# Back projections that give rows of tokens: the stream between stages kept as rows and crossed in two blocks of 128 tokens

## The diff under test

The projections back of ffn, layer0 and layer1 (not that of the mixer) take the activations as the stationary operand, 128 tokens at a time, and the weights as the moving one, 512 columns wide. The result is rows: 128 tokens on the partitions, 1024 features in two banks. Block 0 of the tokens runs `LEAD` = 3 units of weights ahead of block 1. The norm is then one number per partition; the weights of the norm come as a row copied to all partitions (`gam`). The stream is `ht`, rows; it is made from `h` by 16 transposes in ffn, and each layer's input is made from it by 16 transposes. Each layer's first product is now the values `vc`, by blocks of tokens as well; `cq` follows as a plain group of tiles. The row of roots of the next norm comes by two matmuls of ones with a diagonal. The output is stored in four pieces of 256 KB. The strings of `WEAVE` for the three phases are new, and the branch products (`br`) of the layers stand in its line "d" in place of "p".

```diff
-            def out_tile(j, m):
-                ps = bank(out_banks[j][0], ("op", j, m))
-                dense(ps[:, 0:out_n[j]], out_xs(j), ("tile", ("op", j, m)))
...
+            def out_tokens(j, k, b):
...
+                a, c = a[:, k, half(b, 128)], c[:, k, half(b, 128)]
+                pe.wait_ge(("w.hi", u), ("w.lo", u), *evs)
+                for x in range(2):
+                    o = ps_of(("ot", j, b, x))[:, :]
+                    mm(o, a, whi[:, u % NSPL, half(x)], k == 0, False)
+                    mm(o, c, whi[:, u % NSPL, half(x)], False, False)
+                    t = mm(o, a, wlo[:, u % NSPL, half(x)], False, k == n - 1)
...
+            def turn_x(l, b, q):
+                turn(("xt", l, b, q), SD2, [ht[:, b, half(k, 128)] for k in (2 * q, 2 * q + 1)], [("ht", 1 + l, b, q // 2)])
...
+            def root_row(l):
+                ps = bank(SD2, ("rrow", l))
+                for b in range(2):
+                    pe.wait_ge(("rr.d", l, b), ("c.ones",))
+                    t = mm(ps[:, half(b, 128)], ones, diag[:, b, :], True, True)
...
+def across(j, pace):
...
+    for k in range(n):
+        back += pace.over(8)
+        back += [("ot", j, k, 0), ("ot", j, k, 1)] if k < n - LEAD else [("ot", j, k, 0)]
+    back += [("ot", j, k, 1) for k in range(n - LEAD, n)]
+    if j < 3:
+        for i in range(4):
+            back += pace.over(8)
+        back += [("vt", l, b, i) for b in range(2) for i in range(4)]
...
+            def norm_parts(j, b, i):      # ScalarE
...
+                act(tflat[:, half(i)], ps_of(("ot", j, b, i))[:, :], ACT.Square, acc=nsum[:, b, i:i + 1]).then_inc(
+                    *sc.says(("nq", j, b, i), frees=("ot", j, b, i)))
...
+            def norm_parts(j, b, i):      # VectorE
...
+                tt(pg[b][:, half(x)], ps_of(("ot", j, b, x))[:, :], grow[:, half(x)], MUL).then_inc(
+                    *d.says(("ng", j, b, x), frees=("ot", j, b, x)))
+            def norm_root(j, b, i):
+                if i == 0:
+                    d.wait_ge(("nq", j, b, 0), ("nq", j, b, 1))
+                    tt(nsum[:, b, 0:1], nsum[:, b, 0:1], nsum[:, b, 1:2], ADD).then_inc(*d.says(("nr.s", j, b)))
+                elif i == 2:
+                    d.wait_ge(("nr.r", j, b))
+                    e.reciprocal(nsum[:, b, 1:2], nsum[:, b, 0:1]).then_inc(*d.says(("nr.i", j, b)))
+            def stream(j, b, x):
...
+                stt(ht[:, b, half(x)], pg[b][:, half(x)], nsum[:, b, 1:2], ht[:, b, half(x)], MUL, ADD).then_inc(
+                    *d.says(("ht", j, b, x)))
```

More of the change, by code:

```diff
@@ L63 @@
 NRAW, NSPL, AHEAD = 5, 4, 3
+LEAD = 3
 MIXER = 35
@@ L68 @@
 PRE = ("mixpre", "ffnpre", "pre0", "pre1")
+PROJ = (0, 22, 8, 8)
 class Book:
@@ L146, in __init__ @@
     def __init__(self, units):
-        self.units, self.pos, self.cut = units, 0, 0
+        self.units, self.pos, self.cut, self.half = units, 0, 0, []
     def one(self):
@@ L222, in mixer_lines @@
     back = []
-    for step in out_steps(0, 8, pace):
+    for step in out_steps(8, pace):
         (splits if step[0] == "split" else back).append(step)
@@ L348, with out_steps @@
 }
-def out_steps(j, n, pace):
+def out_steps(n, pace):
     out = []
     for m in range(8):
-        out += pace.over(n) + [("op", j, m)]
-    return out + [("opend", j)]
+        out += pace.over(n) + [("op", m)]
+    return out + [("opend",)]
 def apart(steps):
     return [s for s in steps if s[0] != "split"], [s for s in steps if s[0] == "split"]
+def across(j, pace):
+    n, l = PROJ[j], j - 1
+    back = []
+    for k in range(n):
[6 more added lines that the diff above has]
+        back += [("vt", l, b, i) for b in range(2) for i in range(4)]
+    blocks = []
+    for b in range(2):
+        x = [("ns", j, b, i) for i in range(2)] + [("nr", j, b, i) for i in range(3)]
+        if j < 3:
+            x += [("hn", j, b, 0), ("xt", l, b, 0), ("xt", l, b, 1), ("xe", l, b, 0), ("xe", l, b, 1),
+                  ("hn", j, b, 1), ("xt", l, b, 2), ("xt", l, b, 3), ("xe", l, b, 2), ("xe", l, b, 3)]
+            x += [("hq", l, b, i) for i in range(3)]
+        else:
+            x += [("hn", j, b, 0), ("hn", j, b, 1)]
+        blocks.append(x)
+    last = [("rrow", l), ("vc.evac", l, 0), ("vc.evac", l, 1)] if j < 3 else []
+    return back, {"0": blocks[0], "1": blocks[1], "r": last, "b": [("gam", j), ("warm", j)]}
 def ffn_lines(pace):
@@ L376, in ffn_lines @@
         "v": [x for i in range(0, 44, 2) for x in (("ff.gelu", i), ("ff.gated", i), ("ff.parts", i))],
+        "q": [("ht", b, i) for b in range(2) for i in range(2)], **lines,
     }
@@ L398, in tokens @@
         return out
-    m = enter_steps(st, pace) + [("linit", l)]
-    m += tiles(3, "cq", "cq", 3) + pace.over(4) + [("kr", l)]
-    m += tiles(4, "qc", "qc") + tiles(4, "kc", "kc") + tokens("vc") + [("vc.evac", l, 0), ("vc.evac", l, 1)]
+    m = [("linit", l)] + tiles(3, "cq", "cq")
+    pace.half.append(pace.pos // 8)
+    m += pace.over(4, 2) + [("kr", l)]
+    m += tiles(4, "qc", "qc") + tiles(4, "kc", "kc")
     for k in range(4):
@@ L419, in layer_lines @@
             for half in range(2):
-                back += pace.over(4) + [("br", l, 2 * m2 + half, n)]
-    back += out_steps(2 + l, 8, pace)
+                m += pace.over(4) + [("br", l, 2 * m2 + half, n)]
     dense, splits = apart(m)
+    back, lines = across(2 + l, pace)
     back, more = apart(back)
@@ L425, in layer_lines @@
     return {
-        "d": [s for s in dense if s[0] != "res"], "w": splits + more, "p": back, "h": [s for s in dense if s[0] == "res"],
-        "t": [("la.kr", l), ("la.sq", l), ("la.rec", l), ("la.cut", l)],
+        "d": dense, "w": splits + more, "p": back, "t": [("la.kr", l), ("la.sq", l), ("la.rec", l), ("la.cut", l)],
         "a": [("ldma", l)] + [("la.bias", l, i) for i in range(4)],
@@ L432, in layer_lines @@
         + [x for b in range(2) for x in (("sgu.mm", l, b), ("sgu.y", l, b))],
-        "m": [("merge", l, k) for k in range(8)],
+        "m": [("merge", l, k) for k in range(8)], **lines,
     }
@@ L441, in whole_order, with program @@
     assert pace.pos == 8 * units and pace.cut == units, (pace.pos, pace.cut, units)
-    return phases, [("res", 4, k) for k in range(8)] + [("store",)]
-def program(nc, hT, ws, cols, c0, c1, m1, c3, m3, g3, lng, rel, out):
+    return phases, [("store",)], pace.half
+def program(nc, hT, ws, cols, c0, c1, m1, c3, m3, g3, lng, gam, rel, out):
     NU = ws.shape[0]
-    phases, end = whole_order(NU)
+    phases, end, half_units = whole_order(NU)
     def engine_order(lane, do):
@@ L610, in program @@
         hs = [[h[:, k, T - n:T] for k in range(8)] for n in NT]
-        mixed_of = (pcraw, mixed, zs, zs)
+        brel = h[:, :, :].rearrange("p k t -> p (k t)")[:, 0:2048].rearrange("p (a k) -> p a k", a=8)
+        pg = [Sab[b][:, :, :].rearrange("p a t -> p (a t)") for b in range(2)]
+        grow = qc[:, :, :].rearrange("p a t -> p (a t)")
+        diag = r2[:, 0:S2].rearrange("p (b q) -> p b q", b=2)
         def cfg(nm):
@@ L652, in y_parts, with y_tmp_free @@
             return [(w, nm, t) for t in range(4) for w in ("y.hi", "y.lo")]
+        def y_tmp_free(l):
+            return [(w, f"s{l}", t) for t in (2, 3) for w in ("y.hi", "y.lo")] + [("z.s", l, 0, m) for m in (2, 3)]
         def z_before(l, n, m):
@@ L669, in first_keys, with half @@
         def first_keys(st):
-            return [("C", j) if st == 0 else ("up", j) if st == 1 else ("cq", st - 2, j) for j in range(3)]
+            return [("up", j) if st else ("C", j) for j in range(3)]
+        def half(i, n=512):
+            return slice(n * i, n * i + n)
         def tensor(pe):
@@ L708, in xs_of @@
                 n = NT[st]
-                return [(xh[:, k, 0:n], xl[:, k, 0:n], [("x.hi", st, k), ("x.lo", st, k)]) for k in range(8)]
+                evs = [[(w, st, k) for w in ("x.hi", "x.lo")] if st < 2 else
+                       [(w, st, k, b) for b in range(2) for w in ("x.hi", "x.lo")] for k in range(8)]
+                return [(xh[:, k, 0:n], xl[:, k, 0:n], evs[k]) for k in range(8)]
             def enter(st, k):
@@ L737, in squares, with columns @@
                 t.then_inc(*pe.says(("sq.mm", st, k)))
[L739 to L742, removed]
+            def columns():
+                ps = bank(SD0, ("cols",))
+                pe.wait_ge(("rr.r", 0))
+                for b, (k0, kn) in enumerate(FB):
                     t = mm(ps[0:kn, b:b + 1], rr[0:1, k0:k0 + kn], ones[0:1, 0:1], True, True)
-                t.then_inc(*pe.says(("cols.mm", st)))
+                t.then_inc(*pe.says(("cols.mm",)))
             def tile(st, key, half):
@@ L1021, in out_tile @@
[L1021 to L1031 removed]
+            def out_tile(m):
+                evs = [[("oa.hi", m) for m in range(2)] + [("oa.lo", m) for m in range(2)]] * 2
+                evs += [[(w, g, m) for g in range(2) for m in range(2) for w in ("ob.hi", "ob.lo")]] * 4
```

(181 more changed lines are left out.)

200 lines of the change are left out of this document (93 added, 107 removed), and 4 rows, old and new, of the table _n.

## What the kernel has to compute

```python
        mixed = jnp.concatenate([oa, ob, oc], axis=-1) @ w_out[l]
        h = h + rms_norm(mixed, norm_mix_post[l])
        f = causal_dwconv(rms_norm(h, norm_ffn_pre[l]) @ ffn_up[l], ffn_conv[l])
        gate, val = jnp.split(f, 2, axis=-1)
        f = (jax.nn.gelu(gate, approximate=True) * val) @ ffn_down[l]
        h = h + rms_norm(f, norm_ffn_post[l])
...
    for l in range(DEPTH_2):
        xn = rmsnorm(x, pre_g[l])
        proj = xn @ w_in[l]
...
        merged = jnp.sum(gates * br, axis=2)
        x = x + rmsnorm(merged @ w_out[l], post_g[l])
    return x
```

## The kernel as it stood

| | |
|---|---|
| median of 3 runs | 1016.89 us (1013.02 to 1018.35) |
| profiled execution | 1017.91 us, its span 1016.2 us |
| PE busy | 953.3 us (94%), 8242 matmuls |
| PE weight load busy | 888.5 us (87%) |
| DVE busy | 722.0 us (71%) |
| ACT busy | 514.4 us (51%) |
| POOL busy | 256.3 us (25%) |
| DMA moved | 148.69 MB, mean 146 GB/s |
| chain that ended last | PE 86%, DVE 7%, issue 3%, ACT 2% |
| mean granted clock | 0.958 |

### One profiled run, no edit

The page is one execution under the profiler, slowest core; times in us unless marked ns, Lnnn a source line. Parts: engine busy times, 40 slices in busy tenths (PEclk is TensorE's granted clock), DMA queues, the critical chain, the costliest instruction groups (busy, mean ns, idle before and its releaser), DMA issues.

```text
span 1016.2 us, 20255 instructions
## 1 busy us (share of the span) xinstructions
PE 953.3 (94%) x8242; PEld 888.5 (87%) x8242; DVE 722.0 (71%) x1095; ACT 514.4 (51%) x912; POOL 256.3 (25%) x232
## 2 busy tenths in 40 slices
PE   5989998879989999989999999999699999999995
PEld 4877896779989999979899889999698998899995
DVE  6898684468888984487697754586777787655775
ACT  6534363446655554445665544544446564545441
POOL 3342502251222211134121310043341112300233
PEclk9989997798999999979999999999899999999998
DMA  8423220053546565554554434555446434445531
GB/s 305 135 90 106 78 85 3 1 166 104 187 129 193 168 192 191 187 201 142 174 164 140 154 123 138 178 192 179 138 173 192 160 107 138 140 160 186 185 126 42
DMA packets 41565, 148.69 MB, mean 146 GB/s; under 512 B 4608, under 2 KB 5888, under 8 KB 41216
## 3 DMA queue, kind: packets, MB, share of 16 engines
q1 hardware_dynamic: 39888, 141.54, 42.8%
q10 hardware_dynamic: 1584, 5.85, 1.5%
HBM read 146.32 MB, written 1.05 MB: 145 GB/s over the span
## 4 chain that ended last, share of the span: by engine, by line
PE 86%; DVE 7%; issue 3%; ACT 2%; POOL 1%; DMA 0%; ACTq 0%; SPq 0%; POOLq 0%; DVEq 0%
PE ps L679 84%; PE ps L974 2%; DVE h L1464 1%; DVE wlo L1464 1%; DVE r L1892 1%; DVE zs L1464 1%; DVE xl L1472 1%; ACT whi L1122 1%; DVE cv L1472 1%; DMA raw<-in_ws 0%; ACT L1122 0%; DVE rw_pe L1691 0%; POOL gts L2028 0%; POOL wlo L2028 0%; DVE pcraw L1464 0%
## 5 line engine op out<-in xcount | busy, mean ns | idle before, releaser
L679 PE MATMUL ps<-xh,whi 128*128 128x256 f32 (+3 forms) x1536 | 450.4, 293 | 33.9 <-ACT xh L1122 24.4
L679 PE MATMUL ps<-xl,whi 128*128 128x256 f32 (+3 forms) x1536 | 442.0, 288 | 7.4 <-DVE xl L1472 7.2
L679 PE MATMUL ps<-xh,wlo 128*128 128x256 f32 (+3 forms) x1536 | 440.9, 287 | 0.0
L1122 ACT ACTIVATE whi<-raw 128x1024 fp32r<-128x1024 f32 x263 | 277.9, 1058 | 321.5 <-PE ps L679 317.9
L1464 DVE TENSOR_TENSOR wlo<-raw,whi 128x1024 fp32r<-128x1024 f32 x255 | 326.3, 1286 | 139.9 <-ACT whi L1122 139.5
L679 PEld LDWEIGHTS ps<-xh,whi 128*128 128x128 f32 (+1 forms) x1536 | 297.6, 194 | 44.8 <-issue 38.0
L679 PEld LDWEIGHTS ps<-xl,whi 128*128 128x128 f32 (+1 forms) x1536 | 296.7, 193 | 10.0 <-DVE xl L1472 9.0
L679 PEld LDWEIGHTS ps<-xh,wlo 128*128 128x128 f32 (+1 forms) x1536 | 297.7, 194 | 0.0
L2028 POOL TENSOR_TENSOR tmp<-tmp 128x256 f32<-128x256 f32 (+2 forms) x40 | 39.9, 998 | 120.8 <-ACT tmp L1122 120.7
L2028 POOL TENSOR_TENSOR gts<-gts 128x256 f32<-128x256 f32 x32 | 31.2, 984 | 137.8 <-DVE gts L1472 137.2
L679 PE MATMUL ps<-yl,whi 128*128 128x256 f32 x232 | 65.1, 281 | 0.0
(11 more groups left out here) (329 smaller groups left out, 1415.3 us busy)
## 6 DMA issues: line engine op xcount, KB each, us to landing
raw<-in_ws SPq DMA_DIRECT2D x263, 512.0 KB, 3.4
brel<-in_rel ACTq DMA_DIRECT2D x2, 1024.0 KB, 11.1
mt<-in_m ACTq DMA_DIRECT2D x2, 576.0 KB, 4.5
h<-in_hT SPq DMA_DIRECT2D x4, 272.0 KB, 6.3
gts<-in_lng ACTq DMA_DIRECT2D x2, 512.0 KB, 7.7
out<-h SPq DMA_DIRECT2D x8, 128.0 KB, 2.0
gts<-in_g ACTq DMA_DIRECT2D x2, 448.0 KB, 8.2
k<-in_c SPq DMA_DIRECT2D x1, 890.0 KB, 11.2
```

What stands on the lines that cost most here:

```text
L679: return e.matmul(o, l, r, start=start, stop=stop, skip_group_check=True)
L1122: return e.activation(o, a, f, bias=bias, scale=scale, accum_out=acc)
```

## Forecast, written ahead of the run

TensorE was taken to bound the kernel, starving only where stages cross. Savings of 5 + 8.5 + 6.7 + 7, less 2, came to about 25 us, giving 991 us, between 978 and 1005 us.

## On the chip

Faster: a run takes 2.9% less time than it did.

The changed kernel takes 987.72 us (986.51 to 988.38, 4 runs) against 1017.62 us for the kernel before in the same comparison: 29.9 us less, ratio 0.9714 with a 95% interval of 0.9682 to 0.9746. The forecast was 991 us.

The account below looks back on a forecast made before the run.

Parts of the forecast that it names:

- the projections themselves: Projections back: not cheaper, 512 columns taking 0.23 us each, twice 0.116 us, with half as many issued.
- The crossings: Where one stage crosses into the next: TensorE gets the other block's matmuls during a norm, saving 5 and 8.5 us.
- The losses before: TensorE time lost in the old kernel's two stage crossings: about 8.3 us (430 to 440) and 11.5 us (714 to 733).
- what would remain: TensorE time still lost at each stage crossing after the change: about 3 us, transposes included.
- Block 0's chain: Squares, root, scaling and transposes at a crossing: about as long as block 1's 18 remaining matmuls, 4.2 us.
- The tail: End of the kernel: one chain of a few 512-wide operations and a store, 5.5 us instead of 12.2, saving 6.7 us.
- Projections that take their input tile by tile: Projections in all three phases can start before their last input is ready, saving an estimated 7 us.
- The 2 us set aside for the sixteen turns in the feed-forward: The 16 added transposes in the feed-forward: a cost of about 2 us.
- The strongest case for the other side: VectorE weight splits, 1.3 to 1.7 us each, delay the short chains and TensorE: about 1022 us; slower given 0.03.

## Looking back

### Why the prediction was right

The kernel got faster at three places. At the two crossings between stages TensorE has work while a block of 128 tokens is normed, scaled and turned: it works on the other block's matmuls. That gave 12 to 15 of the 29.6 us between the two profiled executions. At the end of the program one short chain stands where eight tiles had stood in a row, which gave 9.0 us together with a wait of 1.4 us that went. The feed-forward gave 7.9 us, 4.7 of them by two waits for weight splits that are gone. (The phase ahead of these places, where nothing was changed, was 2.0 us longer in the changed kernel's profiled execution.)

The runs show the part of the overlap directly. With the lead of three weight units taken from the changed kernel it took 997.75 us instead of 987.72; with the value product of block 0 moved behind both blocks' norms it took 1005.05 us; with both edits 1013.09 us, beside 1015.52 us of the kernel before in the comparison of these runs (it was 1017.62 us in that of the changed kernel). So without the overlap 25.4 of the 29.9 us are lost again. That is more than the crossings had gained, as rows without overlap make a worse crossing than the tiles did: the two stretches with the crossings took 8.6 us longer than in the kernel before.

Point by point:

- That the projections themselves would not get cheaper was right. The wide matmuls start every 0.23 us, the narrow ones every 0.116 us, and the projection back of the feed-forward went from 62.6 to 61.4 us. The Trainium skill, "TensorE: Matmul & The Clock Gate", section "Wait — 56ns, not 53.3ns?", gives starts of back-to-back matmuls N/2.4 GHz plus about 2.5 ns apart at full clock, 215.7 ns for 512 columns, and exactly N/1.2 GHz, 426.7 ns, at the lower one. This kernel's 0.43 us at the lower clock agrees; its 0.23 us at full clock is about 17 ns longer than the page has it, and the measurement decides.
- The crossings were put at 5 and 8.5 us saved. The stretch with the first got 5.4 us shorter and that with the second 9.3 us, 0.9 us of which is a wait at layer0's projection that also went; against another execution of the same code the second is 6.4 us. The mechanism is the forecast one, but the terms under the savings were too small. The losses before were put at 8.3 and 11.5 us from windows of 10 and 19 us, and were about 10.6 and 13.8 us over the whole crossing; what would remain was put at 3 us each, transposes included, and is 5.6 and 8.1 us. The two errors work against each other: the counts give 5.0 and 5.7 us saved. That the first saving came out at 5 us is in this sense luck. Block 0's chain, taken as about as long as block 1's 18 matmuls (4.2 us), was in fact 6.5 us long, 1.6 us of it by two weight splits; TensorE was idle for 1.0 us of it.
- The tail was put at 5.5 us instead of 12.2. Counted alike, from the start of the last projection matmul, it was 12.9 us and is 6.5 us: 6.4 us saved, where 6.7 were forecast. The whole last stretch is 9.0 us shorter, with the wait of 1.4 us in it; about 1 us of it isn't accounted for.
- Projections that take their input tile by tile were put at 7 us over three phases. The size came out, the place didn't, so the size is in part luck. Waits of 4.7 us in the feed-forward and of 0.9 and 1.4 us at the two layers' projections are gone, 7.0 us together, but the 4.7 us had not stood at the start of the projection: they were two waits for weight splits that ended at 299.6 and 337.9 us, 30 to 70 us ahead of it, where VectorE was busy for 17 to 19 of every 20 us. In the changed kernel the last convolution steps run during the projection. VectorE is as busy from 300 to 360 us as it was (55.3 us, 55.4 before), but TensorE starts 505 matmuls there instead of 471. When the kernel before was given the new order of these steps up to the point where they have to be caught up, it lost the two waits, got one of 6.3 us in the projection's first tile and took 1016.75 us against 1015.52: no gain. Whether another order would do without the two waits in the kernel before wasn't tried.
- The 2 us set aside for the sixteen turns in the feed-forward can't be told apart. That phase became 7.9 us shorter in all, 4.7 us of it the two waits.

The strongest case for the other side was that weight splits would stand in the way of the short chains. They do. In the first crossing they lengthen block 0's chain by 1.6 us, most of it under the other block's matmuls. In the second TensorE's longest wait, 1.9 us, is for a split that VectorE makes at 710.12 us though its input is ready at 703.4, and the lower clock after it (0.43 us per wide matmul instead of 0.23, eight times) costs another 1.6 us. That is far from what it would take to undo the gain.

What the prediction said nothing of is how much the rows cost without the overlap. Without it they save nothing in a crossing: with rows and no overlap the first crossing's stretch was 269.4 us against 261.7 us in the kernel before. The old form let the first tile of the next input reach TensorE as soon as it was made; a row block has to be complete in half its features before a single turn can start. That this is the reason is read from the code and wasn't tried by itself, and the orders of VectorE and ScalarE in that run were those laid out for the overlap. Rows pay in the tail (6.4 us saved) and as the form that lets 128 tokens go ahead of the other 128.

### What to carry to other kernels

Where a norm over the whole width stands between two matrix products, split the tokens, not the features: let one block end a few weight units ahead, and give TensorE the other block's products until its input is ready. Size the lead by the whole chain as the timeline shows it, with the other work of its engines inside (6.5 us here, about 4.9 without the weight splits; a longer lead wasn't tried), and look for the second block's cover as well, which was worth more here (17.3 us) than the lead (10.0 us). A product that consumes its inputs one by one also leaves the engines freer before it begins, as their last steps may be left over into it. And when the weights' own preparation shares an engine with the norm, look where it stands in that engine's order: here a split that could have started at 703.4 us started at 710.12, and TensorE waited for it.

### What the runs showed of the hardware

After the waits of the run with the values behind both norms, TensorE came back at the lower of its two levels (1.2 GHz), and 512-column matmuls started 0.43 us apart for 3 us before they were at 0.23 us: 1.4 us on top of the idle time, in one crossing. In the changed kernel's first crossing, where no single wait was over 0.7 us, the granted clock stayed at 1.00; in the second, after one wait of 1.9 us and shorter ones, it was 0.91 over 19 us, and wide matmuls started 0.43 us apart from 711.76 to 715.16 us.

Executions of one kernel with the same code differed by 3 us in a single stretch (284.6 and 287.7 us for the one from layer0's to layer1's last branch matmul, 220.77 and 224.09 us for the start of the mixer's last sums), and 19 runs of the kernel before lay between 1010.41 and 1018.39 us. A difference of a few microseconds between two single traces is no finding here.
